# Forget-gate logits by four column strips, whole-width sums over log f, earlier first scores, and 68 weight copies in place of 71

**Profile.** The page is one execution under the profiler, slowest core; times in us unless marked ns, Lnnn a source line. Parts: engine busy times, 40 slices in busy tenths (PEclk is TensorE's granted clock), DMA queues, the critical chain, the costliest instruction groups (busy, mean ns, idle before and its releaser), DMA issues.

```text
span 2126.6 us, 33194 instructions; the slowest of 8 cores (2110.5 to 2126.6 us)
## 1 busy us (share of the span) xinstructions
PE 1900.0 (89%) x13100; PEld 1044.2 (49%) x13100; DVE 886.5 (42%) x1364; ACT 458.9 (22%) x713; POOL 260.4 (12%) x496
## 2 busy tenths in 40 slices
PE   5899899899889999999996888898888889898986
PEld 3444454565334444444574545554555555554552
DVE  4711021121271220222254455555555655565655
ACT  5642004793241101110131101110110011110110
POOL 0000001000011111001111121111111111111110
PEclk9999899999999999999998899999999999999998
DMA  9999989999999999999999999999999999999996
GB/s 259 198 129 126 122 99 119 134 119 118 155 109 154 136 135 139 137 172 211 131 125 147 197 203 209 199 198 210 213 214 211 211 211 215 210 211 218 219 212 216
DMA packets 70231, 369.60 MB, mean 174 GB/s; under 512 B 9441, under 2 KB 9569, under 8 KB 54497
## 3 DMA queue, kind: packets, MB, share of 16 engines
q0 software_dynamic: 63600, 330.37, 94.4%
q1 hardware_dynamic: 6482, 37.12, 5.2%
HBM read 614.94 MB, written 82.84 MB: 328 GB/s over the span
## 4 chain that ended last, share of the span: by engine, by line
PE 50%; DMA 39%; issue 4%; DVE 4%; ACT 1%; POOL 1%; DVEq 0%; ACTq 0%; POOLq 0%; SPq 0%
DMA arena<-wx 35%; PE ps L671 10%; PE ps L517 5%; PE ps L701 5%; PE ps L686 5%; PE ps L801 4%; PE ps L498 3%; PE ps L552 3%; PE ps L846 2%; PE ps L587 2%; DMA arena<-wd 2%; PE ps L569 2%; PE ps L782 1%; PE ps L615 1%; PE ps L723 1%
## 5 line engine op out<-in xcount | busy, mean ns | idle before, releaser
L1285 DVE TENSOR_TENSOR arena<-arena,ps 128x1024 f32<-128x1024 f32 x256 | 312.0, 1221 | 198.6 <-PE ps L846 196.9
L801 PE MATMUL ps<-arena 128*128 128x512 bf16 x1024 | 279.6, 400 | 111.0 <-DMA arena<-wx 108.7
L846 PE MATMUL ps<-arena 128*128 128x512 bf16 x1024 | 277.7, 396 | 4.0 <-DVE arena L1285 2.5
L782 PE MATMUL ps<-arena 128*128 128x128 bf16 x4096 | 240.5, 220 | 4.2 <-DVE arena L1267 3.3
L782 PEld LDWEIGHTS ps<-arena 128*128 128x128 bf16 x4096 | 232.8, 98 | 4.4 <-issue 4.4
L801 PEld LDWEIGHTS ps<-arena 128*128 128x128 bf16 x1024 | 99.6, 101 | 258.8 <-issue 163.3
L671 PE MATMUL ps<-arena 128*128 128x512 bf16 x1024 | 223.2, 380 | 0.5 <-ACT arena L947 0.3
L431 POOL DMA_DIRECT2D arena<-wx x242 | 128.8, 542 | 690.5 <-PE ps L833 371.4
L846 PEld LDWEIGHTS ps<-arena 128*128 128x128 bf16 x1024 | 102.9, 101 | 139.7 <-issue 31.2
L671 PEld LDWEIGHTS ps<-arena 128*128 128x128 bf16 x1024 | 100.3, 98 | 122.3 <-issue 2.8
L1281 DVE CAST arena<-ps 128x1024 bf16<-128x1024 f32 x64 | 78.4, 1225 | 156.2 <-PE ps L782 156.2
(11 more groups left out here) (182 smaller groups left out, 1889.7 us busy)
## 6 DMA issues: line engine op xcount, KB each, us to landing
arena<-wx POOLq DMA_DIRECT2D x242, 512.0 KB, 21.4
wb<-wx POOLq DMA_DIRECT2D x71, 1024.0 KB, 34.1
arena<-wb POOLq DMA_DIRECT2D x71, 1024.0 KB, 25.5
arena<-wd POOLq DMA_DIRECT2D x104, 512.0 KB, 21.3
arena<-xo SPq DMA_DIRECT2D x16, 1024.0 KB, 16.1
arena<-xp SPq DMA_DIRECT2D x8, 1024.0 KB, 13.3
out<-arena SPq DMA_DIRECT2D x8, 1024.0 KB, 6.0
arena<-g2B SPq DMA_DIRECT2D x1, 1024.0 KB, 34.7
```

Source lines behind the costliest of these rows:

```text
L782: t = e.matmul(psG[:, cc * 128:(cc + 1) * 128], h2[:, j, c_ * 128:(c_ + 1) * 128], Sm[:, j, :], start=(j == 0), stop=(j == 7))
L801: t = e.matmul(ps[:, bank, :], XeT[ex % 2][:, c_, :], w3[:, k, :], start=(c_ == 0), stop=(c_ == 15))
L846: t = e.matmul(ps[:, 2 * hf + nn, :], SgT[x % 8][:, j, :], Yb[x % 4][:, n * 512:(n + 1) * 512], start=(q == 0), stop=(q == 1))
L1285: e.tensor_tensor(out=x1[:, j, hf * 1024:(hf + 1) * 1024], in0=x1[:, j, hf * 1024:(hf + 1) * 1024], in1=psf(2 * hf, 2), op=ALU.add).then_i ...
```

**Timings so far.**

- time, three executions: 2137.30, 2137.52, 2139.63 us (median 2137.52)
- span of the profiled execution, first to last instruction: 2126.6 us
- spans of the eight cores in it: 2110.5 to 2126.6 us
- TensorE busy: 1900.0 us, 89%
- VectorE, ScalarE, GpSimd busy: 42%, 22%, 12%
- mean busy share of the DMA engines, by slice: 90% or more in nearly all
- chain that ended last: TensorE 50%, DMA 39%, issue 4%, VectorE 4%

**Computes.**

```python
log_f = jax.nn.log_sigmoid(f_logit.astype(jnp.float32))   # f_logit: h @ w_in[:, F] + b, 8 heads
c = jnp.cumsum(log_f, axis=1)
...
s = jnp.einsum('bqhd,bkhd->bhqk', qi, k).astype(jnp.float32) * scale
s = s + cqi[..., :, None] - c_k[:, :, None, :]
s = jnp.where(qpos[:, None] >= kpos[None, :], s, -jnp.inf)
p = jax.nn.softmax(s, axis=-1)
...
return (jax.nn.silu(xi @ w_g[e]) * (xi @ w_u[e])) @ w_d[e]   # for each expert e
```

**Patch.** The forget weights are padded from 8 to 32 columns and become the stationary side: for each of 16 steps over the model dimension four products, one per quarter of the tokens, each in its own strip of 32 columns of the array, give the logits transposed in one bank. VectorE copies the bank out, TensorE transposes it back in four pieces after V product 16, and the bias is added on the way out. The sums over log f are one product of 128 columns each, not 16 of 8. The 32nd sum of squares is issued behind the first V product. At the start of attention, score blocks 0 and 1 come ahead of the 48th sum of squares and block 2 behind it, each waiting only for the bank it writes; the first value product waits for that sum. The third copied piece of experts 12, 14 and 16 is dropped, and the marks of the copies in units 4, 5 and 8 are spread accordingly. Where VectorE's or ScalarE's counts only shift by one, the diff is cut.

```diff
@@ -16,7 +16,7 @@
...
-CONV = [(ex, j) for ex in range(2, 32) for j in ((1, 3, 5) if ex == 31 or (ex >= 12 and ex % 2 == 0) else (1, 3))]
+CONV = [(ex, j) for ex in range(2, 32) for j in ((1, 3, 5) if ex == 31 or (ex >= 18 and ex % 2 == 0) else (1, 3))]
@@ -31,7 +31,7 @@
...
     wd_d = din("wd", [26, 128, 8192])
-    wfF_d = din("wfF", [128, 128])
+    wfF_d = din("wfF", [128, 512])
     bgT_d = din("bgT", [128, 32])
@@ -77,11 +77,11 @@
...
         par = smalls[:, 6:8]
-        wf = cv(c, 256, BF16).rearrange("p (k n) -> p k n", k=16); c += 256
+        wf = cv(c, 1024, BF16).rearrange("p (k n) -> p k n", k=16); c += 1024
         fz = cv(c, 512); c += 512
         spt = cv(c, 512); c += 512
-        Cc = cv(c, 512); c += 512
-        pre = cv(c, 512); c += 512
+        Cc = cv(TR + 10 * KB + 512, 512)
+        pre = cv(TR + 11 * KB, 512)
         Cm = cv(c, 512); c += 512
@@ -119,6 +119,7 @@
...
         trt = [cv(TR + 2 * KB + i * 2 * KB, 2 * KB) for i in range(2)]
+        fTs = cv(TR + 2 * KB, 2 * KB)
         QT = cv(A0, 16 * KB, BF16).rearrange("p (h t) -> p h t", h=8)
@@ -343,11 +344,11 @@
...
             3: [(s_qk, v) for v in (18, 21, 24, 27, 30)],
-            4: [(s_vmm, v) for v in (1, 4, 7, 10, 13)],
-            5: [(s_vmm, v) for v in (18, 19, 21, 24, 27, 30)],
+            4: [(s_vmm, v) for v in (1, 5, 9, 13)],
+            5: [(s_vmm, v) for v in (18, 20, 23, 26, 29)],
             6: [(s_vmm, 32), (s_qk, 33), (s_qk, 35), (s_qk, 37)],
             7: [(s_qk, v) for v in (42, 44, 46)],
-            8: [(s_O, 1 + 17 * v) for v in range(11)],
+            8: [(s_O, 1 + 18 * v) for v in range(10)],
             9: [(s_u, 10)],
@@ -501,7 +502,6 @@
...
                     tr_x(4 + n)
-            sumsq(31)
@@ -516,23 +516,26 @@
...
                     t = e.matmul(ps[:, n % 4, :], hTs(k, (n % 16) * 128, 128), w3[:, k, :], start=(k == 0), stop=(k == 15))
                 t.then_inc(s_vmm, 1)
+                if n == 0:
+                    sumsq(31)
                 if n == 15:
                     e.wait_ge(s_wf, 16)
-                    for i in range(16):
-                        for k in range(16):
-                            t = e.matmul(ps[:, 7, i * 8:(i + 1) * 8], hTs(k, i * 128, 128), wf[:, k, :], start=(k == 0), stop=(k == 15))
+                    for k in range(16):
+                        for tg in range(4):
+                            t = e.matmul(ps[32 * tg:32 * tg + 32, 7, :], wf[:, k, :], hTs(k, tg * 512, 512), start=(k == 0), stop=(k == 15), tile_position=(0, 32 * tg))
+                    t.then_inc(s_f, 1)
+                if n == 16:
+                    e.wait_ge(s_fd, 1)
+                    for cc in range(4):
+                        t = e.transpose(ps[:, 7, cc * 128:(cc + 1) * 128], fTs[:, cc * 128:(cc + 1) * 128], ident_f)
                     t.then_inc(s_f, 1)
                 if n == 19:
                     e.wait_ge(s_fa, 2)
                     e.wait_ge(s_qln, 32)
-                    for i in range(16):
-                        t = e.matmul(ps[:, 5, i * 8:(i + 1) * 8], ones_f, spt[:, i * 8:(i + 1) * 8], start=True, stop=True)
-                    t.then_inc(s_f, 1)
-                    for i in range(16):
-                        t = e.matmul(ps[:, 6, i * 8:(i + 1) * 8], triU_f, spt[:, i * 8:(i + 1) * 8], start=True, stop=True)
-                    t.then_inc(s_f, 1)
+                    e.matmul(ps[:, 5, 0:128], ones_f, spt, start=True, stop=True).then_inc(s_f, 1)
+                    e.matmul(ps[:, 6, 0:128], triU_f, spt, start=True, stop=True).then_inc(s_f, 1)
                 if n == 27:
-                    e.wait_ge(s_fd, 24)
+                    e.wait_ge(s_fd, 25)
                     psO = psf(4, 2)
                     for i in range(8):
@@ -553,17 +556,15 @@
...
                 if n:
                     if n == 1:
-                        e.wait_ge(s_fd, 29)
+                        e.wait_ge(s_fd, 30)
                     sumsq(m - 1)
-            sumsq(47)
-
-            e.wait_ge(s_qkd, 48)
-            e.wait_ge(s_qln, 48)
             def scores(b):
...
                 if b >= 4:
                     e.wait_ge(s_P, b - 3)
+                else:
+                    e.wait_ge(s_qkd, 45 + b)
                 k0 = kind * 1024 + i * 128
                 dst = ps[:, b % 4, c0 % 512:c0 % 512 + c1 - c0]
@@ -576,6 +577,8 @@
...
                 e.wait_ge(s_P, b + 1)
+                if b == 0:
+                    e.wait_ge(s_qln, 48)
                 if b % 8 == 0 and p >= 2:
@@ -588,8 +591,10 @@
...
                 t.then_inc(s_O, 1)
-            for b in range(3):
-                scores(b)
+            scores(0)
+            scores(1)
+            sumsq(47)
+            scores(2)
             for b in range(NB):
                 if b + 3 < NB:
@@ -908,18 +913,18 @@
...
                 e.activation(out=Vv[:, n % 16, (n // 16) * 4:(n // 16 + 1) * 4, 0:128], in_=ps[:, n % 4, :].rearrange("p (h d) -> p h d", h=4), func=AF.Copy).then_inc(s_va, 1)
-                if n == 15:
-                    e.wait_ge(s_fd, 1)
+                if n == 17:
+                    e.wait_ge(s_fd, 2)
                     e.activation(out=fz, in_=fz, func=AF.Exp, scale=-1.0).then_inc(s_fa, 1)
...
                 if n == 29:
-                    e.wait_ge(s_fd, 24)
+                    e.wait_ge(s_fd, 25)
                     e.activation(out=Eq, in_=Xo[:, 32:64], func=AF.Exp, scale=SCALE).then_inc(s_fa, 1)
...
                 qk_rstd(m)
-            e.wait_ge(s_fd, 29)
+            e.wait_ge(s_fd, 30)
             e.wait_ge(s_qkd, 48)
@@ -1056,24 +1061,27 @@
...
                     e.wait_ge(s_f, 1)
-                    e.tensor_tensor(out=fz, in0=ps[:, 7, 0:128], in1=bfB, op=ALU.add).then_inc(s_fd, 1)
+                    e.tensor_copy(fTs, ps[:, 7, :]).then_inc(s_fd, 1)
+                if n == 16:
+                    e.wait_ge(s_f, 2)
+                    e.tensor_tensor(out=fz.rearrange("p (j c h) -> p j c h", j=4, c=4), in0=ps[:, 7, :].rearrange("p (c j x) -> p j c x", c=4, j=4)[:, :, :, 0:8], in1=bfB.rearrange("p (j c h) -> p j c h", j=4, c=4), op=ALU.add).then_inc(s_fd, 1)
                 if n == 18:
-                    e.wait_ge(s_f, 2)
+                    e.wait_ge(s_f, 3)
                     e.tensor_copy(fz, ps[:, 5, 0:128]).then_inc(s_fd, 1)
-                    e.wait_ge(s_fd, 2)
+                    e.wait_ge(s_fd, 3)
                     e.tensor_tensor(out=Xo, in0=fz[:, 0:64], in1=fz[:, 64:128], op=ALU.add).then_inc(s_fd, 1)
...
                     for i in range(1, 8):
-                        e.wait_ge(s_fd, 3 + i)
+                        e.wait_ge(s_fd, 4 + i)
                         e.tensor_tensor(out=Pj[:, i * 8:(i + 1) * 8], in0=Pj[:, (i - 1) * 8:i * 8], in1=Xo[:, (i - 1) * 8:i * 8], op=ALU.add).then_inc(s_fd, 1)
-                    e.wait_ge(s_fd, 11)
+                    e.wait_ge(s_fd, 12)
                     e.scalar_tensor_tensor(out=pre[:, 0:64], in0=fz[:, 64:128], scalar=par[:, 1:2], in1=Pj[:, 0:64], op0=ALU.mult, op1=ALU.add).then_inc(s_fd, 1)
                     e.scalar_tensor_tensor(out=pre[:, 64:128], in0=fz[:, 0:64], scalar=par[:, 0:1], in1=Pj[:, 0:64], op0=ALU.mult, op1=ALU.add).then_inc(s_fd, 1)
-                    e.wait_ge(s_f, 3)
-                    e.wait_ge(s_fd, 13)
+                    e.wait_ge(s_f, 4)
+                    e.wait_ge(s_fd, 14)
                     e.tensor_tensor(out=Cc, in0=ps[:, 6, 0:128], in1=pre, op=ALU.add).then_inc(s_fd, 1)
-                    e.wait_ge(s_fd, 14)
+                    e.wait_ge(s_fd, 15)
...
@@ -1375,7 +1383,7 @@
...
-        "wfF": rows(w_in[:, OFF_F:OFF_F + 8]),
+        "wfF": rows(np.pad(w_in[:, OFF_F:OFF_F + 8], ((0, 0), (0, 24)))),
...

```

More of the change, by code:

```diff
@@ L1083, in vector_program @@
                         e.tensor_tensor(out=Cg[:, kind * 32:kind * 32 + 32].rearrange("p (i h) -> p i h", i=4), in0=Cc[:, o:o + 32].rearrange("p (i h) -> p i h", i=4), in1=base, op=ALU.subtract).then_inc(s_fd, 1)
-                    e.wait_ge(s_fd, 20)
+                    e.wait_ge(s_fd, 21)
                     e.tensor_scalar(Xo, Cm[:, 64:128], -1.0 / SCALE, None, ALU.mult).then_inc(s_fd, 1)
-                    e.wait_ge(s_fd, 21)
+                    e.wait_ge(s_fd, 22)
                     e.tensor_copy(Xh, Xo).then_inc(s_fd, 1)
-                    e.wait_ge(s_fd, 22)
+                    e.wait_ge(s_fd, 23)
                     e.tensor_copy(Xhl[:, :, 0:8], Xh.rearrange("p (i n) -> p i n", i=8)).then_inc(s_fd, 1)
@@ L1094, in vector_program @@
                     e.memset(Vv[:, :, :, 128:129], 1.0).then_inc(s_fd, 1)
-                    e.wait_ge(s_fd, 27)
+                    e.wait_ge(s_fd, 28)
                     e.scalar_tensor_tensor(out=selAll.rearrange("p h j -> p (h j)"), in0=iotaH, scalar=pidx8, in1=selAll.rearrange("p h j -> p (h j)"), op0=ALU.is_equal, op1=ALU.add).then_inc(s_fd, 1)
                 if n == 28:
-                    e.wait_ge(s_f, 4)
+                    e.wait_ge(s_f, 5)
```

**Effect.** New time over old: 0.9926, so faster.

| | before | after |
|---|---|---|
| time, median | 2137.52 us (13 executions) | 2121.87 us (13 executions) |
| ratio, 95% interval | | 0.9926 (0.9903 to 0.9948) |
| span of the profiled execution, slowest core | 2126.6 us | 2119.5 us |
| spans of its eight cores, mean | 2118.9 us | 2110.1 us |

The change is 15.7 us faster, 0.74%. The two profiled executions lie only 8.8 us apart in the mean of their cores; the profiled execution of before was one of its fastest (its slowest core is 11 us under the median time), that of after an ordinary one (2119.5 beside 2121.87 us).

A forecast was written before the change was run, and what follows sets the result against it. TensorE was taken to bound the kernel up to the first expert, weight transfers from there. Minus 22.4 us on TensorE, 4 off the dense-weight wait, plus 9.6 for expert pieces: minus 17, 2121 us, range 2111 to 2131.

The forecast's parts named there:

- The four strips at once: Forget logits in the value stage: 64 products in four strips running at once, about 4 us, transposes about 1: minus 9.5.
- The slow case that the forecast named: Forget logits: strips run one after another, each with a slow weight load, over 20 us; part of the 2142 us case.
- The sums in one product each: Sums over log f: 8.9 us in 64 pieces become about 1.2 in two products, minus 7.6 or so.
- The sums of squares: Before the 32nd sum of squares: the wait of 2.3 us goes.
- the first scores: Start of attention: three score blocks (3 us) move into TensorE's idle times of 2.3 and 2.7 us, minus 3.
- Four us from the wait for dense weights: One copy fewer during attention thins the queue where the next dense weights wait: 4 of 8.1 us saved.
- Three pieces read as float32 for 9.6 us: Expert stage: three pieces read as 2 MB float32, not 1 MB converted, 3.2 us per MB: plus 9.6.
- The transfers can follow: Front, up to the experts: each dropped copy takes out 3 MB, 9.6 us of traffic, so transfers keep up with TensorE.

**Why the prediction was right in its sum, and where its steps missed.**

The forecast was 2121 us, minus 17 on 2137.5; measured were 2121.9 us and a ratio of 0.9926 (0.9903 to 0.9948), on a second chip 0.9916 (0.9883 to 0.9950). That the sum came out within 1 us is luck in part: its terms missed by more than that, in both directions.

**The main cause.** The measured gain comes from TensorE's V stage, which fell from 138.8 to 116.2 us (means over eight cores), and in smaller part from the gaps before V and before the scores, 3.1 to 0.4 and 5.9 to 0.4 us; TensorE reaches the experts 28.2 us sooner. It arrives only because three weight copies were dropped with it. With the same faster TensorE work but the 71 copies of before, the kernel took 2123.1 us beside 2122.4 us of the kernel before, a ratio of 1.0002 (0.9991 to 1.0014): a single wait of 22.6 us for the weights of the v projection, 2.3 in the kernel before, took nearly all of it. With 68 copies and the old TensorE work it was slower, ratio 1.0030 (1.0010 to 1.0051). (The V stage with the old work took 136.2 us in that run, so up to 2.6 of the 22.6 us may come from the fewer copies or the chip, and not from TensorE's products.) The queue of transfers and TensorE are both nearly full in the front part, and only shortening both shortens the kernel: the three copies are 28 us of queue (9.3 us each from landing to landing), TensorE's savings 28 us. So the forecast's premise, that TensorE alone bounds the kernel up to the first expert, was half of it.

**The four strips at once: right.** The step took 16 full products, about 4 us, for the 64 strip products, and a saving of 9.5 us. They took 3.6 us, and the forget logits fell from 13.3 to 3.6 us in the mean, 9.7 us. Half of the 13.3 was a stall of 6.5 us after product 223, which ended on every core 1.1 to 1.4 us after a packet of 16 KB on the DMA queue that the profile calls "instruction"; the forecast counted it without naming it, and with 64 products in place of 256 it is gone. When the same products were ordered strip by strip they took 11.4 us, so it is the neighbouring products in different strips that run together. The slow case that the forecast named, over 20 us for strips one after another, would have been 11.4. The Trainium skill, page "TensorE: Matmul & The Clock Gate", section "Part 3: Packing small matmuls — row/col tiling", states that products at different tile positions run at once and gives 2.38 times for three column tiles; the overlap agrees, and this trace has 3.8 times for four tiles (64 x 0.216 = 13.8 us over 3.6).

**The sums in one product each: right in kind, small.** Forecast minus 7.6, measured 9.4 to 0.4 us, minus 9.0: two float32 products of 128 columns took 0.22 us each, not 0.6.

**The clock: missed.** The forecast priced only the instructions removed. Before, the granted clock fell to 1.2 GHz during the 256 tiny products and again during the 64 narrow sum products, and stayed there for the first few microseconds of the V products behind each: 0.88 of full speed in the 15.6 us after the first, 0.95 in the 29 us after the second. Those V products took 15.8 and 29.6 us. Now the clock stays at 2.4 GHz and they take 14.2 and 27.6, although the first figure now has the transposes in it: 3.6 us more gain, of which nothing was in the sum. With the tiny products put back and the sums left merged, the clock fell once and not twice, and the two groups took 15.5 and 27.6 us.

**The sums of squares: right; the first scores: about two thirds kept.** The gap before V fell by 2.7 us (forecast 2.3). The gap before the scores fell by 5.5 us (forecast 3 for the whole step), but part of it moved into the attention stage, where waits of 1.4 and 2.2 us stand between the first blocks. Attention took 113.1 and 113.6 us in the two profiles with the old order, and 115.4 to 119.9, in the mean 117.4, in the six with the new one. Of each, 9 to 12 us are idle stretches of TensorE of over 1 us for which the trace names no releaser, and they differ much from core to core. Of these 225 stretches, 214 hold the end of a packet of the instruction queue, 0.6 to 1.7 us before TensorE goes on, as in the stall above. Without them the stage took 102.9 and 103.1 us in the old order and 106.6 in the mean in the new one, 3.6 more. So 5.5 less 3.6 leaves about 1.9 us for the step. No run took the earlier scores or the later sum of squares back alone.

**Four us from the wait for dense weights: wrong.** The 8.1 us were those of one core. In the mean of the eight cores this wait was 2.3 us before and 1.9 after, 0.4 less; in the run with only the copies changed, and in the change on the second chip, it was gone (0.2), so at most 2.1 us were to be had. It was a reading of the slowest core as if it were all of them. The step also took the wait as it stood, and the faster front would have made it 22.6 us with the old copies: what the dropped copies are worth here is mostly the wait that does not come.

**Three pieces read as float32 for 9.6 us: right.** The stretch that holds the three experts grew by 9.5 us when only the copies were changed (145.7 to 155.2) and by 11.4 in the profile of the change. The estimate of 1 MB over the mean rate of 328 GB/s gave 3.2 us a piece; a copied piece, 1 MB, was measured at 3.1 from landing to landing.

**"The transfers can follow": only just.** The forecast gave the front's traffic a relief of 9.6 us per copy and took it as enough, without a price for the case that it isn't. In the profile of the change the last copy landed at 1105.8 us, 6 us after TensorE had reached the experts, and the interval between the first two Silu was 26.8 us, 7.3 more than before: a wait for expert weights. In the profile on the second chip the same copy landed at 1097.0 us, 3 us before TensorE, and the interval was 17.5 us. In the seven profiles in which the last copy landed before TensorE began the first expert the interval was 17.4 to 19.5 us, and 26.8 in the one in which it did not. Core by core it is plainer: on the 39 cores of these eight profiles where the last copy landed at least 1.7 us before the first expert, the interval was 17.4 to 18.4 us, on the 18 in between 17.4 to 23.6 us, and on the 7 where it landed at least 3.7 us after it, 24.3 to 32.8. Two of the 7 are cores of the kernel before, with 24.3 us on the slowest and 25.9 on the next, so the wait could be read before the change. A term of 0 to 7 us was missing. How often it comes in the timed executions can't be said, since they leave no such trace.

The misses went in different directions. Too little gain was forecast for the clock (3.6 us) and the sums (1.4), too much for the wait for dense weights (3.6) and the first scores (about 1). That is why the front came out close as a whole, minus 28.2 us against minus 26.4, though its terms did not; with plus 9.5 for the pieces it gives minus 18.7 where nothing waits at the first experts, and minus 11.4 where 7.3 us do. The measured minus 15.7 lies between; on the second chip, where the profile has no such wait, the mean span of the cores fell by 18.9 us.

**What stays open.** Why the packets of the instruction queue come late, and whether the fewer copies shorten that stall (6.5 us in the mean before, 4.0 in the run with only the copies changed). Whether the later landing of the last copy in the first profile belongs to that chip or to that execution. And whether the change is at its best with 68 copies: with 66, on the same chip, the ratio to the kernel before was 0.9875 (0.9844 to 0.9906) against 0.9916 (0.9883 to 0.9950), intervals that overlap.

**What to carry to other kernels.**

Where one engine and one queue are both nearly full, a saving on either alone can be worth nothing (here the ratios were 1.0002 and 1.0030), and the wait appears wherever the queue next has to deliver: price the relief of both, and compare when the last background transfer lands with when the engine needs what is queued behind it. A stage of many tiny products cost more than its own time here: the products after it ran at a lower clock, and it waited for instructions (6.5 us in the mean). Merging them gave 3.6 us on top of what was removed. Read a wait on all cores before taking it into a sum: 8.1 us on the slowest core was 2.3 us in the mean.

**What the runs showed of the hardware that was not expected.**

- Strip products in turn were not fully one after another: around each of the three changes of strip four pairs started 5 to 17 ns apart, so 64 products took 11.4 us and not 64 x 0.216 = 13.8 us.
- A stretch of 256 products of 8 columns stalled after 223 of them on every core, in three profiles of kernels that have it, for 3.1 to 8.3 us, and went on 1.1 to 1.5 us after the end of a 16 KB packet of the instruction queue, however long the stall was; with the 64 strip products in their place there is no stall. The same packets end the idle stretches, some 10 us in all, that TensorE has in the attention stage.
- The clock fell to 1.2 GHz while TensorE was busy with tiny products: 4.7 us after the first of them on the slowest core, a microsecond before the stall.
- Two products in float32 of 128 x 128 x 128 took 0.22 us each, start to start, while 16 of 8 columns had taken 3.6 us at the full clock, and the next 16, during which the clock fell, 5.4 us.
